# Expert pairs of a two-layer mixture of experts: split fp32r gather and sum, and larger expert first

### What does this kernel compute?

```python
def hier_moe(h, wr_g, br_g, wr_e, br_e, w_gu, w_down):
    xf = h.reshape(T, D)                                     # T = 256, D = 1024
    p_group = jax.nn.softmax((xf @ wr_g).astype(F32) + br_g.astype(F32), axis=-1)
    pg, gi = lax.top_k(p_group, 1)                           # 1 of 4 groups
    e_logits = ((xf @ wr_e).astype(F32) + br_e.astype(F32)).reshape(T, N_GROUPS, EXPERTS_PER_GROUP)
    e_in = jnp.einsum('tge,tg->te', e_logits, jax.nn.one_hot(gi[:, 0], N_GROUPS, dtype=F32))
    pv, pi = lax.top_k(jax.nn.softmax(e_in, axis=-1), TOP_K) # 2 of its 8 experts
    gates = pg * pv / jnp.sum(pv, axis=-1, keepdims=True)
    expert_id = gi * EXPERTS_PER_GROUP + pi
    return grouped_experts(xf, expert_id, gates, w_gu, w_down)
# an expert: a, b = split(x @ w_gu[e]); (silu(a) * b) @ w_down[e], with 512 hidden values
```

### Which lines change?

The normed tokens are kept as two fp32r tensors, a rounded high part and the rest, on contiguous rows (the transposes that make them write their columns apart by parity). `gather` multiplies both with an fp32r 0/1 matrix: 32 products per pair instead of 16 in fp32. The outputs are scaled by their slot's weight on the way out of PSUM and split the same way; `add_up` multiplies both parts with an unweighted 0/1 matrix: 16 fp32r products instead of 8 in fp32. ScalarE makes both halves of the high part and VectorE both halves of the low part, after it. The slots are shared out 64/64, or 96/32 with the larger expert first, whose weights are then loaded into the first place by a register in the load's address; three variants of `project` and `down` become two. The router's arithmetic for the slots is rewritten, and the load of one small vector (`ffn_gain`) is issued later.

```diff
-            def load_experts(l, pair, j):
+            def load_experts(l, pair, j, swap=None):
                 for a in range(2):
+                    e = ds(2 * pair + a if swap is None else 2 * pair + swap if a == 0 else 2 * pair + 1 - swap, 1)
...
+                sp.wait_ge(S(f"more_known_{l}"), 1)
                 with sp.Fori(1, PAIRS) as i:
+                    swap = sp.value_load(more_i[0:1, ds(i + 3 * PAIRS, 1)], min_val=0, max_val=1)
                     for j in range(PIECES // 2):
                         sp.wait_ge(expert_used, PIECES * (PAIRS * l + i - 1) + 2 * j + 2)
-                        load_experts(l, i, j)
+                        load_experts(l, i, j, swap)
...
                 def gather(half, source):
                     for k in range(4 * half, 4 * half + 4):
                         for tt in range(TT):
-                            last = mm(free[2 + half][:, (k % 4) * P:(k % 4 + 1) * P], every_other(hn_tok[:, tt], k),
-                                      source[:, tt, :], start=tt == 0, stop=tt == TT - 1)
+                            for x in (hn_high, hn_low):
+                                last = mm(free[2 + half][:, (k % 4) * P:(k % 4 + 1) * P], x[:, tt, k * P:(k + 1) * P], source[:, tt, :],
+                                          start=tt == 0 and x is hn_high, stop=tt == TT - 1 and x is hn_low)
...
-                def tiles_of(first):
-                    if first == SLOTS:
-                        return [(slice(0, SLOTS), 0), (slice(SLOTS, P), 1)]
-                    return [(slice(at, at + UNIT), int(at >= first)) for at in range(0, P, UNIT)]
+                tiles_of = {SLOTS: [(slice(0, SLOTS), 0), (slice(SLOTS, P), 1)],
+                            LARGE: [(slice(0, SLOTS), 0), (slice(SLOTS, LARGE), 0), (slice(LARGE, P), 1)]}
...
                 def add_up():
                     for k in range(KT):
-                        last = mm(total[k // 2][:, (k % 2) * SEQ:(k % 2 + 1) * SEQ], y_sb[:, k * P:(k + 1) * P],
-                                  pick_wT.rearrange("p t n -> p (t n)"), start=False, stop=False)
+                        for y in (y_high, y_low):
+                            last = mm(total[k // 2][:, (k % 2) * SEQ:(k % 2 + 1) * SEQ], y[:, k * P:(k + 1) * P], pickT,
+                                      start=False, stop=False)
...
-                    for first in SHARES:
+                    for first in (SLOTS, LARGE):
                         with pe.If(first_rows == first):
                             project(xg, loaded, expert_used, first)
...
-                for q in (0, 2):
-                    t = TILES[f"hn_{l}"] + q
-                    evac(fn(hn_tok[:, 0, q // 2 * 512:(q // 2 + 1) * 512], bank(t)[:, :], ACT.Copy, scale=small[:, 88:89]), t)
+                for q in range(4):
+                    fn(hn_part(hn_high, q), bank(TILES[f"hn_{l}"] + q)[:, :], ACT.Copy, scale=small[:, 88 + q % 2:89 + q % 2]).then_inc(S("hn_high"), 1)
...
                 def take_y(done):
-                    fn(y_sb[:, 0:512], free[2][:, :], ACT.Copy).then_inc(done, 1)
+                    for half in range(2):
+                        fn(y_high[:, half * 512:(half + 1) * 512], free[2 + half][:, :], ACT.Copy, scale=slot_w).then_inc(done, 1)
...
+                def low_of_hn(q):
+                    dve.wait_ge(S("hn_high"), 4 * l + q + 1)
+                    evac(V.scalar_tensor_tensor(hn_part(hn_low, q), bank(TILES[f"hn_{l}"] + q)[:, :], small[:, 88 + q % 2:89 + q % 2],
+                                                hn_part(hn_high.bitcast(f32), q), ALU.mult, ALU.subtract), TILES[f"hn_{l}"] + q)
...
                 def take_pick_wT(done):
-                    V.tensor_copy(pick_wT, free[1][:, 0:SEQ].rearrange("p (t n) -> p t n", t=TT)).then_inc(done, 1)
-
-                def take_y(done):
-                    V.tensor_copy(y_sb[:, 512:1024], free[3][:, :]).then_inc(done, 1)
+                    V.tensor_reduce(slot_w, free[1][:, 0:SEQ], AX.X, ALU.add)
+                    V.tensor_scalar(pickT, free[1][:, 0:SEQ], 0.0, None, ALU.is_gt).then_inc(done, 1)
+
+                def take_y(made, at, done):
+                    for half in range(2):
+                        dve.wait_ge(made, at + half + 1)
+                        eight = slice(half * 512, (half + 1) * 512)
+                        last = V.scalar_tensor_tensor(y_low[:, eight], free[2 + half][:, :], slot_w, y_high[:, eight].bitcast(f32),
+                                                      ALU.mult, ALU.subtract)
+                    last.then_inc(done, 1)
```

More of the change, by code:

```diff
@@ L44 @@
 UNIT = 32
-SHARES = (UNIT, 2 * UNIT, 3 * UNIT)
+SLOTS = P // 2
+LARGE = SLOTS + UNIT
 PIECES = KT + 4
-SLOTS = P // 2
 FURTHER = SEQ // SLOTS - 1
@@ L250, in build @@
         flog = part(wk, 8704, 4, SEQ)[0:FOX_HEADS]
-        hn_tok = part(wk, 0, TT, D)
+        hn_high = parts("hn_high", "work", 0, [TT, D])
+        hn_low = parts("hn_low", "u", 0, [TT, D])
         xg = part(wk, 2048, KT, P)
@@ L257, in build @@
         hidT = part(wk, 5120, 4, P)
-        y_sb = part(wk, 5632, D)
-        pick = part(wk, 6656, TT, P)
+        y_high = parts("y_high", "work", 5632, [D])
+        y_low = parts("y_low", "work", 9728, [D])
+        pick = parts("pick", "work", 6656, [TT, P])
         pick_w = part(wk, 6912, TT, P)
-        pick_more = part(wk, 7168, TT, P)
+        pick_more = parts("pick_more", "work", 7168, [TT, P])
         pick_w_more = part(wk, 7424, TT, P)
-        pick_wT = part(wk, 7680, TT, P)
+        pickT = parts("pickT", "work", 7680, [TT * P])
+        slot_w = small[:, 92:93]
         is_first = part(wk, 7936, TT, P)
@@ L284, in build @@
         pick_e = part(wk, 10752, 3, TT, E)
-        pos = part(wk, 10944, TT, E)
-        e_sum = part(wk, 11008, 4, E)
+        e_sum = part(wk, 10944, E)
+        pair_key = part(wk, 10976, 2, PAIRS)
+        place_of = part(wk, 11008, 2, TT, E)
         room = part(wk, 11136, 2, E)
-        share = part(wk, 11200, 6, PAIRS)
+        share = part(wk, 11200, 10, PAIRS)
         of_group = part(wk, 8704, TT * EPG, GROUPS)
-        over = part(wk, 8768, 2 * PAIRS, 3)
-        key_first = part(wk, 8864, TT, E)
-        by_choice = [part(wk, 8928 + 2 * TT * E * b, 2, TT, E) for b in range(3)]
+        by_choice = part(wk, 8928, 2, 2 * TT, E)
+        steps = part(wk, 9340, FURTHER)
         gone = part(wk, 9312, 2 * TT, FURTHER)
@@ L298, in build @@
         rel_more = sb("rel_more", [P, 2, TT])
-        more_i = sb("more_i", [P, 3 * PAIRS], i32)
+        more_i = sb("more_i", [P, 4 * PAIRS], i32)
         zrow = sb("zrow", [P, E])
@@ L450, in load_ada, with hn_part @@
                 S(f"ada_in_{q % HALVES}"), 16)
+        def hn_part(t, q):
+            return t[:, q % 2, q // 2 * 512:(q // 2 + 1) * 512]
         block = ctx.enter_context(nc.Block())
@@ L461, in load @@
                 sp.dma_start(dense_w[:, at % RING], SOURCE[at].rearrange("(k p) n -> p k n", p=P)).then_inc(dense_in[at % RING], 16)
-            def load_experts(l, pair, j):
+            def load_experts(l, pair, j, swap=None):
                 for a in range(2):
+                    e = ds(2 * pair + a if swap is None else 2 * pair + swap if a == 0 else 2 * pair + 1 - swap, 1)
                     if j < KT // 2:
-                        src = A["expert_w_gu_2"][l, ds(2 * pair + a, 1), j * 2 * P:(j + 1) * 2 * P, :]
+                        src = A["expert_w_gu_2"][l, e, j * 2 * P:(j + 1) * 2 * P, :]
                     else:
-                        src = A["expert_w_down_2"][l, ds(2 * pair + a, 1), (j - KT // 2) * 2 * P:(j - KT // 2 + 1) * 2 * P, :]
+                        src = A["expert_w_down_2"][l, e, (j - KT // 2) * 2 * P:(j - KT // 2 + 1) * 2 * P, :]
                     sp.dma_start(pieces[:, j, a].rearrange("p r n -> p (r n)"), src.rearrange("e (p r) n -> p (e r n)", r=2)).then_inc(
@@ L878, in experts @@
                         wait_evac(pe, out + k)
-                        last = nc.tensor.transpose(bank(t)[:, n * P:(n + 1) * P], h[:, k, tt * P:(tt + 1) * P], ident)
+                        apart = bank(t)[:, n // 2 * 256:(n // 2 + 1) * 256].rearrange("p (r m) -> p m r", r=2)[:, n % 2 * 64:(n % 2 + 1) * 64]
+                        last = nc.tensor.transpose(apart, h[:, k, tt * P:(tt + 1) * P], ident)
                     last.then_inc(tile_ready, 1)
@@ L943, in project @@
                         for half in range(2):
-                            for cols, a in tiles_of(first):
+                            for cols, a in tiles_of[first]:
                                 last = mm(free[half][cols, :], rows[:, k, cols], pieces[:, k // 2, a, k % 2, half * 512:(half + 1) * 512],
@@ L995, in experts @@
                     n_more = pe.value_load(more_i[0:1, ds(i, 1)], min_val=0, max_val=FURTHER)
-                    first_rows = pe.value_load(more_i[0:1, ds(i + 2 * PAIRS, 1)], min_val=UNIT, max_val=P - UNIT)
```

(94 more changed lines are left out.)

5 lines of the change are left out of this document (1 added, 4 removed).

### What does the profiler show before the change?

How to read it: one execution, slowest core, us unless ns; L and a number is a source line. 1 busy time by engine, 2 the same in 40 slices (tenths; PEclk the granted TensorE clock), 3 DMA queues, 4 the chain that set the end, 5 groups by cost and what they waited for, 6 DMA issues and landing times.

```text
span 2206.7 us, 37943 instructions
## 1 busy us (share of the span) xinstructions
PE 2080.8 (94%) x15688; PEld 1519.7 (69%) x15689; DVE 884.1 (40%) x1459; ACT 687.7 (31%) x1070; POOL 80.3 (4%) x119
## 2 busy tenths in 40 slices
PE   7997899998999998889999999989998999999998
PEld 5876899988999898744544444588987444444454
DVE  5866677755643544521111111156366111111112
ACT  3434455253553456511111111144342111111111
POOL 0110111101000200000000000000000000000000
PEclk9998999999999999989999999989998999999999
DMA  9731388912654251689999999625642899999992
GB/s 360 266 128 39 118 306 320 333 42 77 249 190 175 78 189 39 255 330 422 421 422 422 421 422 422 267 90 189 214 189 98 366 421 421 422 422 422 422 422 123
DMA packets 108115, 603.25 MB, mean 273 GB/s; under 512 B 10078, under 2 KB 10532, under 8 KB 58868
## 3 DMA queue, kind: packets, MB, share of 16 engines
q1 hardware_dynamic: 95872, 559.39, 64.0%
q0 software_dynamic: 11872, 42.35, 5.2%
q10 hardware_dynamic: 276, 0.13, 0.0%
HBM read 600.74 MB, written 1.05 MB: 273 GB/s over the span
## 4 chain that ended last, share of the span: by engine, by line
PE 85%; DVE 5%; ACT 4%; DMA 3%; issue 3%; SPq 0%; DVEq 0%; ACTq 0%
PE bank L945 20%; PE bank L957 10%; PE bank L552 10%; PE bank L553 9%; PE bank L554 9%; PE bank L929 6%; PE bank L976 5%; PE bank L582 4%; DMA dense_w<-in_w_in 1%; PE bank L562 1%; PE bank L563 1%; PE bank L561 1%; PE bank L632 1%; DMA dense_w<-in_mlp_w 1%; ACT w_high L428 1%
## 5 line engine op out<-in xcount | busy, mean ns | idle before, releaser
L945 PE MATMUL bank<-expert_w,work 128*32 128x512 f32 (+1 forms) x4032 | 446.1, 593 | 19.1 <-issue 19.1
L945 PEld LDWEIGHTS bank<-expert_w,work 128*32 128x32 f32 (+1 forms) x4032 | 156.7, 110 | 307.0 <-issue 307.0
L435 DVE TENSOR_TENSOR w_low<-dense_w,w_high 128x2048 fp32r<-128x2048 f32 x112 | 256.1, 2290 | 223.5 <-ACT w_high L428 222.9
L428 ACT ACTIVATE w_high<-dense_w 128x2048 fp32r<-128x2048 f32 x120 | 228.6, 1911 | 313.4 <-DMA dense_w<-in_mlp_w 197.6
L957 PE MATMUL bank<-expert_w,work 128*32 128x512 f32 (+1 forms) x2016 | 226.4, 594 | 0.0
L2092 DVE TENSOR_TENSOR work<-work,bank 128x512 f32<-128x512 f32 x32 | 22.0, 688 | 391.4 <-ACT work L1419 391.4
L929 PEld LDWEIGHTS bank<-work 128*128 128x128 f32 x1088 | 137.3, 205 | 43.9 <-issue 43.9
L957 PEld LDWEIGHTS bank<-expert_w,work 128*32 128x32 f32 (+1 forms) x2016 | 63.6, 110 | 144.4 <-issue 144.4
L929 PE MATMUL bank<-work 128*128 128x128 f32 x1088 | 143.7, 293 | 13.9 <-issue 7.7
L552 PE MATMUL bank<-u_pairs_mlp,w_high 128*128 128x256 f32 x512 | 146.1, 285 | 7.3 <-ACT u_pairs_mlp L1144 5.9
L553 PE MATMUL bank<-u_pairs_mlp,w_low 128*128 128x256 f32 x512 | 145.6, 284 | 0.0
(11 more groups left out here) (387 smaller groups left out, 3610.3 us busy)
## 6 DMA issues: line engine op xcount, KB each, us to landing
expert_w<-in_expert_w_gu SPq DMA_DIRECT2D x256, 1024.0 KB, 13.5
expert_w<-in_expert_w_down SPq DMA_DIRECT2D x128, 1024.0 KB, 9.8
dense_w<-in_mlp_w SPq DMA_DIRECT2D x64, 1024.0 KB, 5.3
dense_w<-in_ret_w_in SPq DMA_DIRECT2D x24, 1024.0 KB, 5.3
u<-in_ada_w POOLq DMA_DIRECT2D x40, 512.0 KB, 6.0
work<-in_ada_w POOLq DMA_DIRECT2D x40, 512.0 KB, 7.0
dense_w<-in_fox_w_in SPq DMA_DIRECT2D x16, 1024.0 KB, 5.1
dense_w<-in_w_in SPq DMA_DIRECT2D x12, 1024.0 KB, 7.9
```

What stands on the lines that cost most here:

```text
L428: nc.scalar.activation(HIGH_OF[at], dense_w[:, at % RING], ACT.Copy, scale=scale).then_inc(S("w_high_ready"), 1)
L435: ins = nc.vector.tensor_tensor(w_low[:, at % RING], dense_w[:, at % RING], high, ALU.subtract)
L945: last = mm(free[half][cols, :], rows[:, k, cols], pieces[:, k // 2, a, k % 2, half * 512:(half + 1) * 512], start=k == 0, stop=k == KT - 1)
```

### What were the times without the change?

| | |
|---|---|
| time, median of 3 runs | 2210.24 us (2209.28 to 2216.31) |
| profiled execution: its time, its span | 2208.49 us, 2206.7 us |
| TensorE matmuls busy | 2080.8 us (94%) |
| mean granted TensorE clock | 0.974 |
| VectorE, ScalarE busy | 884.1 us (40%), 687.7 us (31%) |
| DMA over the span | 603.25 MB, mean 273 GB/s |
| chain that ended last, by engine | PE 85%, DVE 5%, ACT 4%, DMA 3%, issue 3% |
| its largest lines in the mixtures | L945 `project` 20%, L957 `down` 10%, L929 `gather` 6%, L976 `add_up` 5% |

### What did the forecast say?

TensorE at 29.6 us a pair was taken as the limit, with saturated DMA loads close behind; 14 us saved in each of two mixtures, 28 us in all, gave 2182 us, range 2168 to 2216.

### Faster or slower?

New time over old: 1.0167, so slower.

The change makes the kernel slower: 2246.89 us median (2241.92 to 2248.44) against 2209.76 us before in the same comparison, ratio 1.0167 with a 95% interval of 1.0128 to 1.0206. The profiled executions differ by as much: spans of 2245.4 and 2206.7 us, 38.7 us apart.

A forecast was written before the change was run, and what follows sets the result against it.

The forecast's parts named there:

- sharing out the slots anew changes nothing on TensorE: In the expert products: sharing slots 64/64 issues half as many products over the same columns and should change nothing.
- split fp32r products save TensorE time: TensorE per pair: sum from 3.62 to 1.9 us, gather from 4.04 to 3.8; a pair from 29.6 to 27.7 us.
- The feared case: Gather: 128-column fp32r no faster than fp32, 8.1 us not 4.0, pair 32 us, time near 2285; slower overall 0.23.
- the loads cap the gain: In each mixture: a faster TensorE wins at most 14 us; beyond it the loads bound the loop.
- the whole lead that the loads have over it: At each mixture's end: TensorE trails the loads by some 14 us, all used up before 16 pairs save 30 us.
- The longer way out of PSUM behind the last pair and the router's arithmetic, about even: Behind the last pair: about 1 us more, paid by the shorter last sum; the router's arithmetic stays about as long.

### Why was the prediction wrong?

The forecast was 2182 us, faster by 28; the kernel took 2246.89, slower by 37 (ratio 1.0167).

**The step that failed: that sharing out the slots anew changes nothing on TensorE.** The forecast reckoned only with the 64/64 variant, and put the new 96/32 one, which issues 64, 32 and 32 columns, at nothing without a reason. Three pairs of the first mixture take it: the trace has 2144 records of the first expert product, 1072 products, 48 more than 32 pairs of 32, and a pair shared 96/32 has 16 more. In such a pair the first product takes 31.78 us and the second 15.95, where a 64/64 pair takes 13.90 and 7.09: 26.7 us more, 80 us for three pairs. **Products of unlike width didn't run side by side on the array**: a 64-column product kept about 1.0 us to itself, and the two 32-column ones beside it another 0.98 us, while four of 32 or two of 64 crossed together in 0.87. That is the cause of the measured loss, shown from both sides. With these three pairs issued as four times 32 columns, and the rest of the change kept, the kernel took 2187.99 us, faster than before by 1.1% (ratio 0.9886, 0.9846 to 0.9927). With mixed widths alone put into the kernel before, where they touch 31 pairs, it took 3009.79 us in its one execution. Halving the number of width changes at equal work saved only 10.7 of the 80 us: 0.135 us go with each change, and each pass of 512 moving columns that unlike widths no longer share takes 0.86 us.

The Trainium skill's page TensorEngine Tiling (Array Packing), section Key Properties, says that changing the tiling mode, not just the tile, drains TensorE. The traces agree: the products of one width take their own 0.86 us before those of another width begin, which is the larger part of the loss, and 0.135 us more go with each change. That section gives neither size.

The net loss of the first mixture is less than 80 us, 51.6 between the first and the last turn of its hidden values (a step that comes once a pair), because the change's gains run against it. Of the ten intervals that no slow pair touches, the first four take TensorE's own 27.15 us instead of the 29.6 before, then three take 28.9 to 29.8, and the three behind the slow pairs, which gave the loads time to get ahead, take 27.15 again.

**The forecast that split fp32r products save TensorE time: right.** A pair fell from 29.6 to 27.15 us where nothing else bound it; the forecast was 27.7. From start to start, the sum takes about 2.1 us instead of 3.6 and the gather 3.6 instead of 3.9, which saves 1.5 and 0.2 us where the forecast had 1.7 and 0.2. The rest is a term that the forecast didn't have: from the start of a second product to the start of the next first one it is 6.9 us (1805.99 to 1812.91) instead of 7.6 (1791.30 to 1798.89 in the kernel before), because idle time ahead of the first product has gone. What took it away, no run shows. The feared case, that fp32r with 128 columns is no faster than fp32 and a gather costs 8.1 us, didn't come: the 32 gather products took 3.6 us (1216.25 to 1219.88), 0.11 us apart. The timeline of the last of them in the kernel after:

```profile
1219.65 0.27 PE L941 MATMUL bank<-pick,hn_high 128*128 128x128 f32 x1
1219.76 0.28 PE L941 MATMUL bank<-pick,hn_low 128*128 128x128 f32 x1
```

**The forecast that the loads cap the gain: right, but its size was off, 9 us per mixture instead of 14.** After its first few pairs at 27.15 us the second mixture settles to 29.8 us a pair. That the bytes are what holds it there was tried: with half of the second weights not loaded (10 MB a pair instead of 12) the pairs stayed at 27.15 us to the end, 407.2 us from first to last turn instead of 434.9 (both with the three uneven pairs issued as four times 32 columns). The forecast let TensorE use up the whole lead that the loads have over it, 14 us, up to the very last piece. But TensorE has to wait earlier than that, for the last piece of the first weights, and what it does behind that piece stays. The timeline of TensorE in the kernel after, its last pair (start us, length us, in brackets the idle time before and who ended it), and the DMA view of 2128 to 2245 us in 40 slices:

```profile
2198.67 3.65 PE L954 MATMUL bank<-expert_w,work 128*64 128x512 f32 x16 [0.91 <-DMA expert_w<-in_expert_w_gu]
2203.65 3.65 PE L954 MATMUL bank<-expert_w,work 128*64 128x512 f32 x16 [1.32 <-DMA expert_w<-in_expert_w_gu]
2210.86 0.71 PE L979 MATMUL bank<-const,work 128*128 128x128 f32 x4
2211.41 0.38 PE L974 MATMUL bank<-const,work 128*128 128x128 f32 x2
2213.63 7.09 PE L966 MATMUL bank<-expert_w,work 128*64 128x512 f32 x32
```

```profile
DMA  9999999999999999999999999999700000000026
```

The first product starts its last part at 2203.65, when those weights have landed; gather, turns, sum and the second product then take until 2220.7. The last piece landed at about 2212 (28 full slices of 2.9 us and most of a 29th), so the second product ends 8.7 us after it. Before, it ended 17.9 us after (2182.9 against about 2165). The difference, 9.2 us, is the gain that the second mixture shows (9.1 us). The forecast had reckoned that the end could come within about 3.5 us of the last piece.

**The longer way out of PSUM behind the last pair and the router's arithmetic, about even: right, but for 4 us.** From the last turn to the end of the span the kernel takes 33.8 us instead of 34.5, from the last turn of the first mixture to the first of the second 303.4 instead of 307.6. These 4 us the sum didn't have, and no run shows what they come from. Ahead of the first turn it is 978.4 instead of 977.4 us, and the kernel after and three variants of it, alike up to there, differ by more than that (971.7 to 980.1), so nothing is read from it.

Without the mixed widths the kernel took 2187.99 us, inside the forecast's range around 2182. That it comes so near is in part luck: the two mixtures gave about 9 us each instead of 14, and the stretch between them about 4 us that the sum didn't have. The branch that only three of 32 pairs take decided the sign.

### What carries over to other kernels?

Give products that are to run side by side on the array one width: where a case like this one needs 96 and 32 columns, issue four of 32 rather than 64, 32 and 32, even if that means more instructions. Four of 32 columns took no longer here than two of 64 (7.07 and 7.09 us for half of a first product), and the lost overlap more than doubled the time (31.78 instead of 13.90 us). Price every variant that a change leaves in the code, the rare ones too, and ask what the data does with it; the counts of records tell afterwards which variant ran how often. Where a faster engine is to use up the lead that the loads have over it, look for the first piece in the loop that it will have to wait for: what is left to do behind that piece stays, however soon the last one lands.

### What did the runs show of the hardware?

- fp32 products of unlike widths on separate columns of the array ran one after the other, with the wide one first and with the narrow ones first: 1.98 us for 64 + 32 + 32 columns with 512 moving columns, 0.87 us for 4 x 32 or 2 x 64.
- With each change of width 0.135 us more go, from the same products with four and with two changes for each k (3.97 and 3.70 us).
- fp32r products with 128 moving columns follow each other every 0.11 us, and those with 256 every 0.12 us: half the columns save almost nothing. What sets the 0.11 us, no run here shows.
